# Gated linear attention heads: order of GpSimd's weight splits, 64-column score products, Silu later; 64 columns of v in attention's second kind

## The chip, the cores and the metric

The kernel runs on one core of one Trainium2 chip. The metric is the device time of one execution in microseconds (us); before the change the median of three runs is 2813.25 (2808.80 to 2813.52). Lower is better. Five engines work side by side: TensorE (PE; its weight loads are listed apart as PEld), VectorE (DVE), ScalarE (ACT), GpSimd (POOL) and SyncE (SP), which issues all DMAs. Each runs its own instruction list in order and waits on semaphores.

## The reference

Two decoder layers over 1024 tokens of width 1024, in float32. Layer 0 mixes tokens with two groups of softmax heads (the "first kind", 4 differential heads, and the "second kind", 8 dilated heads computed two at a time, each with 64 columns of v). Layer 1 mixes them with 4 gated linear attention heads. Each is followed by a SwiGLU feed-forward part. What matters here is the gated head:

```python
def gla(q, k, v, log_a):            # chunks of 64 in the reference; q, k: 128 wide, v: 256 wide
    def step(state, inp):
        qc, kc, vc, gc = inp
        b = jnp.cumsum(gc, axis=-2)
        diff = b[:, :, :, None, :] - b[:, :, None, :, :]
        decay = jnp.where(causal, jnp.exp(jnp.where(causal, diff, 0.0)), 0.0)
        attn = jnp.einsum('bhijk,bhjk->bhij', qc[:, :, :, None, :] * decay, kc)
        o = jnp.einsum('bhij,bhjv->bhiv', attn, vc) + jnp.einsum('bhik,bhkv->bhiv', qc * jnp.exp(b), state)
        ...                          # state = exp(b_last) * state + (kc * exp(b_last - b))^T vc
    ...
o = rmsnorm(gla(q, k, v, log_a), head_g) * silu(r)
```

## The kernel before

All large weight products are made of float32 values split in two: ScalarE rounds a raw unit of weights (128 x 1024) to `w_hi`, GpSimd subtracts to get `w_lo` ("a split", L511), and PE does 24 matmuls of 512 columns per unit: 16 with `w_hi`, then 8 with `w_lo`. Two slots of raw, high and low weights alternate; SyncE loads a raw slot when the split of its last unit is done, and ScalarE rounds into a high slot when PE has finished with it. PE may not begin the eight `w_lo` matmuls of a unit before its split is done.

**The gated heads** (`gated` on each engine) run one after another. The second half of the layer's input projection isn't finished when they begin: its units ("late units", `late(h, j)`, six per head, L809) are cut into pieces of single matmuls and placed by hand between the head's own work on PE. A head runs so:

- PE makes the gate values (L825), then late units 0 and 1 in one piece. Meanwhile ScalarE and VectorE turn the gates into their running sum `gb` (scans at L1720), within eight blocks of 128 tokens.
- The causal 128 x 128 score block of each of the eight token blocks is put together from a diagonal (j = 0) and seven levels (`LEVELS`). At level lv the block is cut into pieces of 2m tokens, m = 64 >> lv; queries of the later half of a piece meet keys of its earlier half. For each level GpSimd subtracts a reference value from `gb` (`differences`, L522; two buffers `g_dif`), ScalarE takes exponentials (L1240, L1241), VectorE multiplies the earlier halves with k (L1740) and the later halves with q (L1741) into `gx[lv % 2]`, and PE multiplies `gx` by itself, 128 x 128 for each of the eight blocks (L848). VectorE then copies the part that the level's mask allows from PSUM into `attnT` with two predicated copies of 512 columns (`masked`, L1732). The difference of level lv waits for the products of level lv - 2, which free its buffer.
- VectorE's list per level is: L1740, L1741, then the masked copy of the product one step back. After level 0 it also makes `qe` and `ke` (L1745, L1747). ScalarE's list at level 3 holds the copies of the turned `ke` (L1255), at level 4 the eviction of late unit 2 (L1204) and `w_hi` of late unit 4 (L1199).
- PE's list per level is: product, a piece of late unit 2 or 3, and at some levels transposes (v at L837, ke at L876). The pieces are 10, 6, 6, 2 + 4, 6, 6, 6 and 2 matmuls behind j = 0 to 7.
- GpSimd's list is: split 2, differences 0 and 1, split 3, differences 2 to 4, split 4, differences 5 and 6, split 5, and splits 0 and 1 of the next head. The last head has no late units 4 and 5 and so no split 4 between its differences.
- When all masks are done, the chunk products follow (L885, L891, L894): a serial pass over the eight blocks, with the state kept by VectorE (L1758) and each output read by ScalarE (L1274, L1275). Ahead of the first read ScalarE applies Silu to r (L1270) and then loads the table of Sqrt (L1065). At the end PE turns the output (L902), and VectorE multiplies it with Silu of r (L1777). After the last head ScalarE rounds six blocks of it to `h_hi` (L1061) and VectorE makes their low parts, for the output projection.

**Attention, second kind** (`weigh`, L740): for each of two heads c, PE multiplies the turned weights with all 128 columns of `v_tok` (both heads' v), into columns 128c to 128c + 127 of bank 6; ScalarE reads the 64 that belong to the head (L1143).

Of the kernel before, what the change touches and what calls it, by code (L numbers as in the profile page):

```python
# [11 lines left out]
P = 128  # L12
# [10 lines left out]
LEVELS = 7  # L23
# [24 lines left out]
def trunk_kernel(nc, xT, cT, weights, ada_w, ada_bT, norm_gT, lam_p, subln_g, w_g2, b_g2, head_g,  # L48
# [5 lines left out]
    with ctx:  # L54
# [277 lines left out]
        def _(sp):  # L332
# [111 lines left out]
            def gated():  # L444
# [9 lines left out]
                def begin(h):  # L454

                    sp.wait_ge(g_pred, 16 * h + 1)
                    for dst, src in ((wg2[0:C_RANK, :], w_g2), (bg2[:, :], b_g2)):
                        sp.dma_start(dst, src[h] if isinstance(h, int) else src[bass.ds(h, 1)].rearrange("u p n -> (u p) n")).then_inc(g_w, 16)
                    sp.dma_start(gq[:, 0:HALF], rows(h, 1).rearrange("p u n -> p (u n)")).then_inc(g_qk, 16)
                    sp.dma_start(gk[:, 0:HALF], rows(4 + h, 1).rearrange("p u n -> p (u n)")).then_inc(g_qk, 16)  # L460
                    late(h, 0)
                    late(h, 1)
# [43 lines left out]
        def _(pool):  # L506
# [41 lines left out]
            def head(h, last):  # L548
                late(h, 2)
                for lv in range(LEVELS):  # L550
                    differences(h, lv)
                    if lv == 1:
                        late(h, 3)
                    if lv == 4 and not last:
                        late(h, 4)
                if not last:
                    late(h, 5)
                    late(h + 1, 0)
                    late(h + 1, 1)
# [15 lines left out]
        def _(pe):  # L575
# [136 lines left out]
            def attention_block(kind, b, slot, last=False):  # L712
# [19 lines left out]
                def weigh(n):  # L732
# [4 lines left out]
                    for c in range(1 if kind == 0 else 2):  # L737
                        for kb in range(n + 1):

                            mm = pe.matmul(bank(6)[:, c * P:(c + 1) * P], wT[n % 2][c][:, kb, :],  # L740
                                           v_tok[:, kb, :], start=kb == 0, stop=kb == n)
# [71 lines left out]
            def gated():  # L813
# [7 lines left out]
                def head(h, last):  # L821
# [19 lines left out]
                    for j in range(LEVELS + 1):  # L841
                        pe.wait_ge(g_x, 8 * h + j + 1)

                        pe.wait_ge(g_pred, 16 * h + 2 * max(0, j - 1) + 1)
                        for n in range(8):
                            t = slice(n * P, (n + 1) * P)
                            a, b = (gx[:, (j - 1) % 2, t], gx[:, (j - 1) % 2, t]) if j else (gk[:, t], gq[:, t])
                            mm = pe.matmul(bank(2 * (j % 2) + n // 4)[:, (n % 4) * P:(n % 4 + 1) * P], a, b,  # L848
                                           start=True, stop=True)
                        mm.then_inc(g_s, 1)  # L850
                        if j == 0:
                            late(h, 2, 0, 10)
# [5 lines left out]
                        elif j < 3:  # L858
                            late(h, 2, 4 + 6 * j, 10 + 6 * j)
                        elif j == 3:  # L860
                            late(h, 2, 22, 24)
                            late(h, 3, 0, 4)
                        elif j < 7:
                            late(h, 3, 6 * j - 20, 6 * j - 14)
                        else:
                            late(h, 3, 22, 24)
# [11 lines left out]
                    pe.wait_ge(g_pred, 16 * h + 16 + 1)  # L878
# [111 lines left out]
        def _(a):  # L990
# [115 lines left out]
            def attention():  # L1106
# [7 lines left out]
                def block_(kind, b, slot, last):  # L1114
# [16 lines left out]
                    def output(n):  # L1131
# [8 lines left out]
                        else:  # L1140
                            a.wait_ge(w_done, 8 * b + n + 1 + 1)
                            for c in range(2):
                                op = a.activation(o_sb[:, n, 64 * c:64 * c + 64], bank(6)[:, 192 * c:192 * c + 64], ACT.Copy,  # L1143
# [63 lines left out]
            def gated():  # L1207
# [9 lines left out]
                def head(h, last):  # L1217
# [18 lines left out]
                    for lv in range(LEVELS):  # L1236
# [20 lines left out]
                        if lv == 4:  # L1257
# [10 lines left out]
                    a.drain()  # L1268
                    a.wait_ge(g_r, 16 * h + 16)
                    a.activation(gvr[:, :, :], gvr[:, :, :], ACT.Silu).then_inc(g_silu, 1)  # L1270
# [6 lines left out]
                    a.activation(ms, ms, ACT.Sqrt, bias=eps_c, scale=1.0 / C_DV).then_inc(g_root, 1)  # L1277
                    if last:
# [126 lines left out]
        def _(v):  # L1405
# [297 lines left out]
            def gated():  # L1703
# [4 lines left out]
                def head(h, last):  # L1708
# [16 lines left out]
                    def masked(j):  # L1725
# [4 lines left out]
                        mask = (j - 1) % (LEVELS + 1)  # L1730
                        for n in range(2):
                            v.copy_predicated(attnT[:, 4 * n:4 * n + 4, :],  # L1732
                                              masks[:, mask:mask + 1, :].broadcast_to([P, 4, P]),
                                              bank(2 * (j % 2) + n).rearrange("p (n i) -> p n i", i=P)).then_inc(g_pred, 1)
# [238 lines left out]
```

## Time and profile before

| | |
|---|---|
| median of 3 runs | 2813.25 us (2808.80 to 2813.52) |
| the profiled execution | 2814.57 us, of which 2812.8 us lie between its first and last instruction |
| PE busy | 2633.5 us, 94% of the span; PEld 2150.8 us |
| DVE, ACT, POOL busy | 1169.0, 1032.7, 1005.3 us |
| masked copies (L1732) | 64, 43.1 us in all |
| granted TensorE clock, mean | 0.971 of full speed |

A row of the timeline gives the start in us from the span's start, the duration, engine, line and operation, what it writes and reads, how many like instructions it merges, and in brackets the idle time of the engine ahead of it with what ended that. Ends of matmuls are modelled, so neighbours overlap by some 0.1 to 0.2 us. The heads begin at 1634.0 us and repeat every 81.7 us; the rows below are of head 0 (and of the last head where said), whose level part begins at 1646.66 with the diagonal's product.

### The profile page before, as it was taken

Reading aid. Unit: us, or ns where it says so; the run is one execution under the profiler, and the core shown is the slowest. Engines: PE = TensorE matmul, PEld = TensorE weight load, DVE = VectorE, ACT = ScalarE, POOL = GpSimd, SP = SyncE. Lnnn points to the kernel's source line nnn. Section 1 sums busy time; section 2 is a strip of 40 time slices with the busy share of each in tenths; the row PEclk is TensorE's granted clock in tenths of the full one; section 3 lists DMA queues with packets and bytes.
Section 4 is the critical chain, followed back from the end, with each engine's and each line's share of the span. In section 5 each row is a group of like instructions: output and inputs, shape, how many; then the busy total and the mean of one; then the engine's idle time right before and its main releaser. Section 6 shows DMA issues by size and latency. Waiting matters only on the chain.

```text
span 2812.8 us, 35068 instructions
## 1 busy us (share of the span) xinstructions
PE 2633.5 (94%) x12488; PEld 2150.8 (76%) x12488; DVE 1169.0 (42%) x1617; ACT 1032.7 (37%) x1676; POOL 1005.3 (36%) x436
## 2 busy tenths in 40 slices
PE   5999899989999999999999988887999999999997
PEld 3777777777788888888887777676768888888885
DVE  7476655441520154310556556556342015410045
ACT  3455543343432234322333245554443223422222
POOL 0111101004544444444444443332544444444443
PEclk9999999999999999999999989998999999999998
DMA  6233322234222222223237521111222322222223
GB/s 250 75 105 106 113 91 92 89 120 142 90 98 94 98 94 96 97 97 97 97 101 242 188 68 68 46 66 38 90 75 91 97 96 97 97 97 97 95 96 108
DMA packets 87907, 287.92 MB, mean 102 GB/s; under 512 B 9664, under 2 KB 9984, under 8 KB 87808
## 3 DMA queue, kind: packets, MB, share of 16 engines
q1 hardware_dynamic: 87808, 286.61, 30.2%
q8 instruction: 61, 1.00, 0.1%
q14 instruction: 38, 0.31, 0.0%
HBM read 268.75 MB, written 17.83 MB: 102 GB/s over the span
## 4 chain that ended last, share of the span: by engine, by line
PE 49%; issue 30%; POOL 10%; DVE 5%; ACT 2%; DMA 1%; DVEq 1%; SPq 1%; POOLq 0%; ACTq 0%
PE ps L592 10%; PE ps L596 10%; PE ps L593 10%; POOL w_lo L511 8%; PE ps L740 3%; PE ps L928 3%; PE ps L934 3%; PE ps L931 3%; PE ps L706 2%; PE ps L727 2%; DMA arena<-ada_w 1%; POOL ybuf L522 1%; POOL arena L522 1%; PE ps L809 1%; DMA w_raw<-weights 1%
## 5 line engine op out<-in xcount | busy, mean ns | idle before, releaser
L511 POOL TENSOR_TENSOR w_lo<-w_raw,w_hi 128x1024 fp32r<-128x1024 f32 x370 | 904.0, 2445 | 1741.3 <-ACT w_hi L998 938.2
L592 PE MATMUL ps<-h_hi,w_hi 128*128 128x512 f32 x2248 | 897.9, 399 | 29.6 <-DVE h_lo L1448 12.1
L593 PE MATMUL ps<-h_lo,w_hi 128*128 128x512 f32 x2248 | 884.1, 393 | 0.0
L596 PE MATMUL ps<-h_hi,w_lo 128*128 128x512 f32 x2248 | 558.0, 391 | 0.0
L998 ACT ACTIVATE w_hi<-w_raw 128x1024 fp32r<-128x1024 f32 x290 | 306.7, 1058 | 658.9 <-PE ps L596 362.7
L592 PEld LDWEIGHTS ps<-h_hi,w_hi 128*128 128x128 f32 x2248 | 426.5, 190 | 141.0 <-issue 23.6
L593 PEld LDWEIGHTS ps<-h_lo,w_hi 128*128 128x128 f32 x2248 | 427.6, 190 | 88.7 <-issue 2.9
L596 PEld LDWEIGHTS ps<-h_hi,w_lo 128*128 128x128 f32 x2248 | 424.4, 189 | 88.6
L1866 DVE TENSOR_TENSOR arena<-arena,ps 128x512 f32 (+1 forms) x88 | 60.6, 688 | 779.6 <-PE ps L596 779.6
L1881 DVE TENSOR_TENSOR a_lo<-arena,a_hi 128x512 fp32r<-128x512 f32 x88 | 205.4, 2334 | 206.9 <-ACT a_hi L1379 206.9
L1365 ACT ACTIVATE arena<-ps 128x512 f32<-128x512 f32 x88 | 52.7, 599 | 325.1 <-PE ps L596 325.1
L928 PE MATMUL ps<-a_hi,w_hi 128*128 128x512 f32 x672 | 167.0, 390 | 0.3
L934 PE MATMUL ps<-a_hi,w_lo 128*128 128x512 f32 x672 | 166.0, 389 | 0.0
L931 PE MATMUL ps<-a_lo,w_hi 128*128 128x512 f32 x672 | 166.0, 389 | 0.0
L928 PEld LDWEIGHTS ps<-a_hi,w_hi 128*128 128x128 f32 x672 | 125.9, 188 | 27.8 <-issue 1.9
L931 PEld LDWEIGHTS ps<-a_lo,w_hi 128*128 128x128 f32 x672 | 126.2, 188 | 26.2
L934 PEld LDWEIGHTS ps<-a_hi,w_lo 128*128 128x128 f32 x672 | 126.2, 188 | 26.1
L1128 ACT ACTIVATE pr_flat<-pr_flat,small 128x256 f32<-128x256 f32 (+7 forms) x128 | 98.3, 769 | 107.6 <-DVE small L1624 107.5
L740 PE MATMUL ps<-arena,wt_flat 128*128 128x128 f32 x864 | 111.0, 281 | 8.8 <-ACT wt_flat L1122 8.8
L740 PEld LDWEIGHTS ps<-arena,wt_flat 128*128 128x128 f32 x864 | 105.1, 198 | 10.4 <-ACT wt_flat L1122 10.4
L848 PE MATMUL ps<-arena 128*128 128x128 f32 x512 | 76.5, 312 | 38.8 <-DVEq L1742 38.6
L848 PEld LDWEIGHTS ps<-arena 128*128 128x128 f32 x512 | 71.7, 222 | 45.9 <-DVEq L1742 25.4
(197 smaller groups left out, 2606.1 us busy)
## 6 DMA issues: line engine op xcount, KB each, us to landing
w_raw<-weights SPq DMA_DIRECT2D x370, 512.0 KB, 3.5
arena<-ada_w SPq DMA_DIRECT2D x80, 512.0 KB, 3.6
arena<-ada_w SPq DMA_DIRECT2D x8, 1024.0 KB, 15.0
x<-xT SPq DMA_DIRECT2D x4, 2048.0 KB, 13.4
proj<-stage SPq DMA_DIRECT2D x12, 512.0 KB, 4.5
arena<-proj SPq DMA_DIRECT2D x8, 512.0 KB, 3.7
y_hi_d<-a_hi SPq DMA_DIRECT2D x7, 512.0 KB, 2.6
y_lo_d<-a_lo SPq DMA_DIRECT2D x7, 512.0 KB, 3.9
```

The costliest lines, as they stand in the source:

```text
L511: pool.tensor_tensor(w_lo[:, s, :], w_raw[:, s, :], w_hi[:, s, :].bitcast(f32), ALU.subtract).then_inc(lo_done, 1)
L592: pe.matmul(bank(b), w, high[:, k, :], start=k == 0, stop=False)
L593: pe.matmul(bank(b), w, low[:, k, :], start=False, stop=False)
L596: mm = pe.matmul(bank(b), w_lo[:, s, k * P:(k + 1) * P], high[:, k, :], start=False, stop=k == KB - 1)
L740: mm = pe.matmul(bank(6)[:, c * P:(c + 1) * P], wT[n % 2][c][:, kb, :], v_tok[:, kb, :], start=kb == 0, stop=kb == n)
L848: mm = pe.matmul(bank(2 * (j % 2) + n // 4)[:, (n % 4) * P:(n % 4 + 1) * P], a, b, start=True, stop=True)
L928: pe.matmul(bank(m), w_hi[:, slot, cols[m]], a_hi[:, s, :], start=first, stop=False)
L931: pe.matmul(bank(m), w_hi[:, slot, cols[m]], a_lo[:, s, :], start=False, stop=False)
L934: mm = pe.matmul(bank(m), w_lo[:, slot, cols[m]], a_hi[:, s, :], start=False, stop=False)
L998: a.activation(w_hi[:, slot, :], w_raw[:, slot, :], ACT.Copy).then_inc(hi_done, 1)
L1128: a.activation(pr[n % 2][:, c, 0:K], pr[n % 2][:, c, 0:K], ACT.Exp, bias=nmx[:, 2 * n + c:2 * n + c + 1], accum_out=rs[:, 2 * n + c:2 * n ...
L1881: v.tensor_tensor(a_lo[:, u % 2, :], act[:, u, :], a_hi[:, u % 2, :].bitcast(f32), ALU.subtract)\
```

## The change

1. GpSimd's list of a head becomes: split 2, differences 0 to 3, split 3, differences 4 to 6, split 4, split 5, and so on.
2. At levels 1 to 7 PE takes as moving operand only the 64 later-half columns of each block, so a product is 128 x 64 and all eight fit one bank; VectorE copies them with one predicated copy over the later-half columns of `attnT`, whose runs are of 64, 32, ... 1 elements. The diagonal is as before. `g_pred` counts 9 per head where it counted 16, and the waits follow.
3. The pieces of late units behind j = 0 to 7 become 16, 4, 4, 4, 4, 4, 4 and 8.
4. ScalarE evicts late unit 2 and makes `w_hi` of late unit 4 at level 3, behind the copies of the turned ke, where that stood at level 4.
5. ScalarE applies Silu to r after the last chunk read and the square root of the norms.
6. In attention's second kind a matmul moves 64 columns of v, and the two heads' outputs lie side by side in bank 6.

```diff
@@ gpsimd, head
                 late(h, 2)
                 for lv in range(LEVELS):
                     differences(h, lv)
-                    if lv == 1:
+                    if lv == 3:
                         late(h, 3)
-                    if lv == 4 and not last:
-                        late(h, 4)
                 if not last:
+                    late(h, 4)
                     late(h, 5)
@@ tensor, weigh
-                            mm = pe.matmul(bank(6)[:, c * P:(c + 1) * P], wT[n % 2][c][:, kb, :],
-                                           v_tok[:, kb, :], start=kb == 0, stop=kb == n)
+                            d = slice(0, P) if kind == 0 else slice(64 * c, 64 * c + 64)
+                            mm = pe.matmul(bank(6)[:, d], wT[n % 2][c][:, kb, :], v_tok[:, kb, d], start=kb == 0, stop=kb == n)
@@ tensor, gated, head
-                        pe.wait_ge(g_pred, 16 * h + 2 * max(0, j - 1) + 1)
+                        if j > 2:
+                            pe.wait_ge(g_pred, 9 * h + j + 1)
                         for n in range(8):
                             t = slice(n * P, (n + 1) * P)
-                            a, b = (gx[:, (j - 1) % 2, t], gx[:, (j - 1) % 2, t]) if j else (gk[:, t], gq[:, t])
-                            mm = pe.matmul(bank(2 * (j % 2) + n // 4)[:, (n % 4) * P:(n % 4 + 1) * P], a, b,
-                                           start=True, stop=True)
+                            if j:
+                                a = gx[:, (j - 1) % 2, t]
+                                mm = pe.matmul(bank(2 + j % 2)[:, n * 64:(n + 1) * 64], a,
+                                               a.rearrange("p (c u t) -> p c u t", u=2, t=128 >> j)[:, :, 1, :], start=True, stop=True)
+                            else:
+                                mm = pe.matmul(bank(n // 4)[:, (n % 4) * P:(n % 4 + 1) * P], gk[:, t], gq[:, t], start=True, stop=True)
                         mm.then_inc(g_s, 1)
                         if j == 0:
-                            late(h, 2, 0, 10)
+                            late(h, 2, 0, 16)
...
                         elif j < 3:
-                            late(h, 2, 4 + 6 * j, 10 + 6 * j)
-                        elif j == 3:
-                            late(h, 2, 22, 24)
-                            late(h, 3, 0, 4)
+                            late(h, 2, 12 + 4 * j, 16 + 4 * j)
                         elif j < 7:
-                            late(h, 3, 6 * j - 20, 6 * j - 14)
+                            late(h, 3, 4 * j - 12, 4 * j - 8)
                         else:
-                            late(h, 3, 22, 24)
+                            late(h, 3, 16, 24)
@@ scalar, output of the second kind
-                                op = a.activation(o_sb[:, n, 64 * c:64 * c + 64], bank(6)[:, 192 * c:192 * c + 64], ACT.Copy,
+                                op = a.activation(o_sb[:, n, 64 * c:64 * c + 64], bank(6)[:, 64 * c:64 * c + 64], ACT.Copy,
@@ scalar, gated, head
-                        if lv == 4:
+                        if lv == 3:
                             late_evict(h, 2, gvr[:, 0, HALF:S])
...
-                    a.drain()
-                    a.wait_ge(g_r, 16 * h + 16)
-                    a.activation(gvr[:, :, :], gvr[:, :, :], ACT.Silu).then_inc(g_silu, 1)
                     load_sqrt()
...
                     a.activation(ms, ms, ACT.Sqrt, bias=eps_c, scale=1.0 / C_DV).then_inc(g_root, 1)
+                    a.wait_ge(g_r, 16 * h + 16)
+                    a.activation(gvr[:, :, :], gvr[:, :, :], ACT.Silu).then_inc(g_silu, 1)
@@ vector, masked
-                        mask = (j - 1) % (LEVELS + 1)
-                        for n in range(2):
-                            v.copy_predicated(attnT[:, 4 * n:4 * n + 4, :],
-                                              masks[:, mask:mask + 1, :].broadcast_to([P, 4, P]),
-                                              bank(2 * (j % 2) + n).rearrange("p (n i) -> p n i", i=P)).then_inc(g_pred, 1)
+                        if j == 0:
...
+                        else:
+                            m = 128 >> j
+                            late_half = lambda t, n: t.rearrange("p n (c u t) -> p n c u t", u=2, t=m)[:, :, :, 1, :]
+                            v.copy_predicated(late_half(attnT, 8), late_half(masks[:, j - 1:j, :], 1).broadcast_to([P, 8, 64 // m, m]),
+                                              bank(2 + j % 2).rearrange("p (n c t) -> p n c t", n=8, t=m)).then_inc(g_pred, 1)
```

## Rows read from the trace of the kernel before

**Rows 1.** Stretches from:to: length, then busy PE, PEld, DVE, ACT, POOL, clock, DMA

```profile
1646.60:1691.90 45.30, 33.77 (x201) 29.67 (x201) 33.10 (x39) 18.57 (x30) 19.49 (x9) 0.85 0.10 36
1891.90:1932.00 40.10, 31.39 (x201) 27.43 (x200) 35.34 (x39) 18.42 (x30) 19.98 (x9) 0.91 0.15 53
```

**Rows 2.** PE's timeline, head 0: products of levels 1, 2, 3, 6, then chunk products

```profile
1656.91 3.78 PE L848 MATMUL ps<-arena 128*128 128x128 f32 x16 [5.14 <-DVEq L1742]
...
1664.08 2.05 PE L848 MATMUL ps<-arena 128*128 128x128 f32 x16 [1.03 <-DVEq L1742]
...
1667.35 2.04 PE L848 MATMUL ps<-arena 128*128 128x128 f32 x16
...
1682.56 3.78 PE L848 MATMUL ps<-arena 128*128 128x128 f32 x16 [4.25 <-DVEq L1742]
1685.99 2.59 PE L809 MATMUL ps<-h_hi,w_lo 128*128 128x512 f32 x6
1688.42 1.95 PE L848 MATMUL ps<-arena 128*128 128x128 f32 x16
...
1691.90 0.70 PE L885 MATMUL ps<-ybuf,arena 128*128 128x256 f32 x2 [1.07 <-DVE arena L1732]
...
1697.96 0.70 PE L891 MATMUL ps<-ybuf,arena 128*128 128x256 f32 x2 [1.13 <-ACT ybuf L1275]
```

**Rows 3.** GpSimd's timeline, head 0: split 3, split 4, difference of level 5

```profile
1653.48 2.79 POOL L511 TENSOR_TENSOR w_lo<-w_raw,w_hi 128x1024 fp32r<-128x1024 f32 x1
...
1675.16 2.38 POOL L511 TENSOR_TENSOR w_lo<-w_raw,w_hi 128x1024 fp32r<-128x1024 f32 x1 [5.98 <-ACT w_hi L1199]
1677.50 1.89 POOL L522 TENSOR_TENSOR ybuf<-arena 128x1024 f32<-128x1024 f32 x1
```

**Rows 4.** VectorE's timeline, head 0, from the second product of level 0

```profile
1653.99 2.84 DVE L1741 TENSOR_TENSOR arena<-arena 128x512 f32<-128x512 f32 x1
1657.01 2.96 DVE L1745 TENSOR_TENSOR arena<-arena 128x1024 f32<-128x1024 f32 x1 [0.19 <-issue]
...
1661.39 1.36 DVE L1732 COPY_PREDICATED arena<-masks,ps 128x512 f32<-128x512 uint8 x2 [0.28 <-issue]
...
1663.24 0.68 DVE L1741 TENSOR_TENSOR arena<-ybuf,arena 128x512 f32<-128x512 f32 x1
```

**Rows 5.** ScalarE's timeline, head 0: turned ke, Silu of r, next head's w_hi

```profile
1671.25 1.09 ACT L1255 ACTIVATE arena<-ps 128x512 f32<-128x512 f32 x2 [4.02 <-PE ps L876]
...
1692.55 1.28 ACT L1270 ACT_TABLE_LOAD   x1
1693.84 1.91 ACT L1270 ACTIVATE arena<-arena 128x2048 f32<-128x2048 f32 x1
...
1710.17 1.05 ACT L1199 ACTIVATE w_hi<-w_raw 128x1024 fp32r<-128x1024 f32 x1
```

**Rows 6.** The last head's timelines: levels 5 and 6, chunk products, h_hi

```profile
1921.83 2.82 POOL L511 TENSOR_TENSOR w_lo<-w_raw,w_hi 128x1024 fp32r<-128x1024 f32 x1
...
1922.34 2.85 DVE L1741 TENSOR_TENSOR arena<-ybuf,arena 128x512 f32<-128x512 f32 x1
...
1925.28 0.94 PE L848 MATMUL ps<-arena 128*128 128x128 f32 x6 [1.89 <-DVEq L1742]
...
1938.04 0.80 PE L891 MATMUL ps<-ybuf,arena 128*128 128x256 f32 x1 [3.14 <-ACT ybuf L1275]
...
1942.71 0.48 DVE L1758 SCALAR_TENSOR_TENSOR arena<-arena,small,ps 128x256 f32<-128x256 f32 x1 [2.08 <-PE ps L894]
...
1947.36 0.48 DVE L1758 SCALAR_TENSOR_TENSOR arena<-arena,small,ps 128x256 f32<-128x256 f32 x1 [0.81 <-PE ps L894]
...
1949.68 3.21 ACT L1061 ACTIVATE h_hi<-arena 128x512 fp32r<-128x512 f32 x6
```

**Rows 7.** PE's timeline elsewhere: late matmuls, passes of one column, of 128 columns

```profile
1644.85 1.98 PE L809 MATMUL ps<-h_hi,w_lo 128*128 128x512 f32 x8
...
30.08 1.84 PE L967 MATMUL ps<-ones,arena 128*128 128x1 f32 x16
...
580.83 3.81 PE L740 MATMUL ps<-arena,wt_flat 128*128 128x128 f32 x32 [0.90 <-ACT wt_flat L1122]
```

More of the change, by code:

```diff
@@ L454, in begin @@
                 def begin(h):
-                    sp.wait_ge(g_pred, 16 * h + 1)
+                    sp.wait_ge(g_pred, 9 * h + 1)
                     for dst, src in ((wg2[0:C_RANK, :], w_g2), (bg2[:, :], b_g2)):
@@ L877, in head @@
                                 mm.then_inc(g_kt, 1)
-                    pe.wait_ge(g_pred, 16 * h + 16 + 1)
+                    pe.wait_ge(g_pred, 9 * h + 9 + 1)
                     pe.wait_ge(g_ktr, 2 * h + 2)
@@ L1729, in masked @@
                         v.sem_inc(waited, 1)
-                        mask = (j - 1) % (LEVELS + 1)
-                        for n in range(2):
-                            v.copy_predicated(attnT[:, 4 * n:4 * n + 4, :],
-                                              masks[:, mask:mask + 1, :].broadcast_to([P, 4, P]),
-                                              bank(2 * (j % 2) + n).rearrange("p (n i) -> p n i", i=P)).then_inc(g_pred, 1)
+                        if j == 0:
+                            for n in range(2):
+                                v.copy_predicated(attnT[:, 4 * n:4 * n + 4, :],
+                                                  masks[:, LEVELS:LEVELS + 1, :].broadcast_to([P, 4, P]),
+                                                  bank(n).rearrange("p (n i) -> p n i", i=P)).then_inc(g_pred, 1)
+                        else:
[3 more added lines that the diff above has]
+                                              bank(2 + j % 2).rearrange("p (n c t) -> p n c t", n=8, t=m)).then_inc(g_pred, 1)
                     v.tensor_tensor(chunk(ke), chunk(gb)[:, :, P - 1:P].broadcast_to([P, 8, P]), chunk(gb), ALU.subtract).then_inc(g_ekd, 1)
```

## The prediction

> **What bounds the kernel now.** I read the slices of the page first: TensorE (PE) is busy nine tenths nearly everywhere, and the one long stretch at eight is that of the gated heads, some 75% of the way through. The table by stretches prices it [rows 1]: the level part of head 0, from its first score product to its first chunk product, takes 45.3 us with 33.8 of PE busy, at a mean granted clock of 0.85. The same part of the last head takes 40.1. PE's own timeline then says where head 0 loses it [rows 2]: idle 5.14 us ahead of level 1, 1.03 ahead of level 2, 4.25 ahead of level 6, 1.07 ahead of the chunk products, and 1.13 in the middle of those. After the two long gaps the 16 passes of a level product take 3.78 us, against 2.05 at level 2: half clock. So this stage is bound by the chain GpSimd difference, ScalarE exponentials, VectorE products, PE, and by the clock that PE loses in its gaps.
>
> What stands behind each gap is read from the other engines. Ahead of level 1, VectorE's second product takes 2.84 us where its equals take 0.68 [rows 4]; a weight split of GpSimd lies over it, 1653.48 to 1656.27 [rows 3], and the product ends 0.6 after the split. Ahead of level 6, GpSimd's fifth difference starts only at 1677.50, behind a split that waited 5.98 us for its w_hi (to 1675.16) [rows 3]; ScalarE, VectorE and PE all wait for that difference. The last head has no such split there, and is 5.2 us shorter.
>
> **GpSimd's order (gain).** Both splits move. Walking head 0 with the durations of the rows: without the split at 1653.48, the product of level 0 ends at 1653.99 + 0.68 = 1654.67, so level 1 starts at 1654.8, 2.1 early. VectorE's next work is unchanged (1657.01 to 1663.92, ending with a mask pair of 1.36 and two products [rows 4]), so level 2 starts at 1661.9, still 2.1 early. But now split (h,3) stands right behind the difference of level 3 (1661.9 to 1663.8), and catches VectorE's second product of level 2. The last head shows this pattern at level 5: split 2.82 at 1921.83, product 2.85 at 1922.34, PE idle 1.89 [rows 6]. That product ends at about 1667.4; level 3 starts where it did (1667.35), and **the first 2.1 us are given back**. Level 4 starts at 1671.1, 0.4 earlier than before, bounded by PE.
>
> ScalarE now has the eviction (0.6) and w_hi (1.0) of the next weights ahead of the exponentials of level 4, behind the copies of the turned ke (1671.25 before, now 1670.9) [rows 5]. So the exponentials end at 1674.5, and level 5 starts at 1675.9, 1.0 later than before. The difference of level 5 is long done by then: that of level 6 runs 1675.9 to 1677.8 with split (h,4) behind it, the pattern of rows 6 again, and level 6 starts at 1681.5 (1682.56 before).
>
> **Smaller late pieces (no PE time saved).** The 48 late matmuls of the level part are spread as 16, 4, 4, 4, 4, 4, 4, 8; one costs 0.227 us ((1.98 - 0.39)/7 [rows 7]). Levels 6 and 7 then take 16 x 0.112 + 4 x 0.227 = 2.7 and 1.8 + 8 x 0.227 = 3.6 us. With hand-over 0.1 the chunk products start at 1688.0 against 1691.90: **3.9 us saved per head at full clock**. The eight pieces after the last product also hide the last mask, so the 1.07 idle is gone.
>
> **64 columns (nothing).** In fp32 a matmul is two passes, each with its weight load. 32 passes of 128 columns took 3.81 us, (3.81 - 0.28)/31 = 0.114 each; 16 passes of one column took 1.84, (1.84 - 0.25)/15 = 0.106 [rows 7]. So 64 columns lie between 0.106 and 0.114; I take 0.112, near the 128 end, and between 0 and 0.1 us is saved on a product of 16. The same holds for attention's second kind: 576 passes, at most 576 x 0.008 = 4.6 us off PE, with a last pass that may end some 0.05 sooner for each of 32 outputs; I take 0. The output sits in other columns of the same bank: free.
>
> The Trainium skill (TensorE: Matmul & The Clock Gate, Back-to-back issue gap) puts the isolated gap at 134 cycles for 128 columns and about 60 for 64; by it a 64-column pass would cost half. The same page (LDWEIGHTS) gives a weight load the time of its 128 columns whatever moves. The one-column row stands with the second rule and against the first.
>
> **One masked copy for two.** A mask pair costs 1.36 [rows 4], one copy of 512 elements 0.73: 7 x 0.63 = 4.4 us off VectorE per head. In the walk it shortens levels 2 to 5 but then waits for GpSimd, so nothing of it is added. Strided runs down to one element are the unknown: VectorE's products at these strides cost 0.68 like the others, so I take 0.73; at twice that VectorE is back to the pair.
>
> **Silu behind the chunk products.** Before, 1.91 of Silu between two table loads of 1.28 stands between w_hi and the first read of a chunk [rows 5]; PE idles 1.13 for it [rows 2]. Moved, one table load stays ahead and the read starts at 1691.2, while PE needs it by 1692.9: 1.1 saved per head. At its new place, 1709.7 to 1712.9, it delays evictions and w_hi of the next head by 3.2; PE wants that w_hi at 1717.0 and has it at 1714.5 (1711.2 before [rows 5]), and VectorE wants Silu at 1714.7. Hidden, with 1.8 to spare. In the last head nothing hides it: h_hi is written from 1952.9 instead of 1949.68 [rows 6], VectorE's low parts follow, and the output projection starts 1.2 later. Against that the chunk gap of 3.14 [rows 6] shrinks by 2.0, and the half clock that followed it (three chunks of 0.48 + 2.08 = 2.56 us for 0.48 + 0.81 = 1.29 [rows 6]) may go: 3.8.
>
> **The sum at full clock.** Three heads x (3.9 + 1.1) = 15.0. Last head: its level part becomes the 41.3 us of the others against 40.1, -1.2; then +2.0 + 3.8 - 1.2: +3.4. Together 18.4 us.
>
> **The clock.** The new walk leaves PE idle 3.5 us ahead of level 2, 2.9 ahead of level 3, 2.1 ahead of 5 and 2.9 ahead of 6. Rows show a fall to half clock after 5.14, 4.25 and 3.14, and none after 1.03, 1.13 and 1.89; 2.9 and 3.5 lie where it can fall, and products of 64 columns keep PE's array less busy between them. A stretch at half clock ahead of level 2 costs little, since PE waits anyway. One over levels 3 or 6 costs what the rows show at level 6: 1682.56 to 1688.42 is 5.86 us, against 3.27 for the same work at full clock (1667.35 less 1664.08), 2.6. I take **one such stretch per head: 4 x 2.6 = 10.4**.
>
> **Forecast.** 18.4 - 10.4 = 8.0 us. The profiled execution took 2814.57 (span 2812.8), so 2806.5 for it; it lies 1.3 over the median, so 2805.2 for the median. 0.2% is 5.6 us, about what a measurement of this kernel can tell from no change.
>
> **Rivals.**
> 1. *No fall that costs.* All gaps under 3 us leave the clock alone: 18.4, 2794.8. For it: 1.89 did no harm. Against: 3.14 did. Chance 0.22.
> 2. *Half clock through the levels (slower).* Once fallen, PE fills its gaps with slow work and never regains the clock, with half-empty columns. A level then takes 3.43 (1682.56 to 1685.99) + 4 x 0.41 (1685.99 to 1688.42 for six) = 5.1 us, seven of them with both turnings (3.4) and four pieces more (1.7) end at 1695.6: 3.7 late, less 1.1 for Silu, 2.6 x 3; the last head 8.9 late and 1.2 at its end, less 2.0: 16, so 2829. It decides from 5.0 us per head: more half-clock delay than that on PE's path and the change loses. Chance 0.13, with partial forms from 2819.
> 3. *The clock falls in attention.* The last weighing of each second-kind head, 32 passes, takes 3.8 us and would take 7.0 at half clock; columns halve there too. Once in each of four heads: +13, so 2818. Nothing in the rows forces it. Chance 0.12.
> 4. *The masked copy costs its old pair or more* (short runs): levels 2 to 5 then lose 0.6 each where VectorE sets the pace, 2.5 per head, 10 in all; 2815. The change then doesn't do what it says. Chance 0.07.
> 5. *64 columns halve a pass.* 576 x 0.056 = 32 us off attention: 2773. This is what the first rule quoted above would bring. Chance 0.02.
> My forecast holds 0.44, its own range 2800 to 2810.
>
> **How the numbers follow.** Faster by over 0.2% (under 2807.6): most of the forecast (0.38), rivals 1 and 5: 0.62. Within: 0.06 of the forecast, most of 3 and 4: 0.23. Slower: rival 2 and the rest: 0.15. The range reaches from rival 1 with 2 us of its own to the top of rival 3: 2793 to 2818.
>
> **What would show it.** PE's timeline of head 0: idle of about 3.5, 2.9, 0, 2.1, 2.9 and 0 us ahead of levels 2 to 7, none ahead of the chunk products; two VectorE products near 2.8 us per head, at levels 2 and 5, beside a split; level products of 16 passes still 1.9 us; one masked copy of 0.73; no wait of PE for ScalarE in the chunks; L740 with its old time. The granted clock of each level part decides between forecast, 1 and 2. The prediction is wrong if the second split of the pair misses VectorE's product, if a pass gets cheaper with its columns, or if the half-clock stretches fall elsewhere.

## The result, and the profile after

| | median | runs | ratio to before, 95% interval |
|---|---|---|---|
| before, run beside it | 2812.63 us | 4 | |
| the changed kernel | 2836.74 us (2830.07 to 2839.46) | 4 | 1.0081 (1.0068 to 1.0093) |

The change makes the kernel 0.8% slower, some 23 us; 2805.2 was predicted, with a range of 2793 to 2818. The profiled execution of the changed kernel has a span of 2837.7 us. Ratios, here and below, are taken against runs of the kernel before made beside those of the kernel in question, so they can differ a little from a ratio of the medians; one execution of e3's ten ran at a mean granted clock of 0.56 (4393 us) and is left out of its ratio.

First the slices of the granted clock, in tenths of full speed (2.4 GHz; the only other level in these traces is half, 1.2 GHz); the second line is that of the changed kernel.

```profile
PEclk9999999999999999999999989998999999999998
```

```profile
PEclk8999999988999999999999988887999999999998
```

Eights have appeared in two places: in attention's second kind (the ninth and tenth slice), and all through the gated heads, where the last has a seven. The first slice differs too, as it does in e1 below, which is as fast as before. The stretch of the second kind, in both kernels (the first line is before; columns as in [rows 1]: length, busy times, clock, DMA share, GB/s):

```profile
350.00:680.00 330.00, 303.52 (x1847) 251.91 (x1848) 145.01 (x376) 132.91 (x310) 42.88 (x20) 0.96 0.31 109
```

```profile
350.00:680.00 330.00, 304.91 (x1768) 256.48 (x1767) 146.05 (x376) 125.45 (x299) 30.71 (x13) 0.89 0.30 103
```

A mean clock of 0.96 is about 330 x 0.04 / 0.5 = 26 us at half clock, 0.89 is 73 us; the granted clock in the two traces has 23.9 and 75.1 us. Following one and the same instruction through both traces, the outputs of the second kind (L1143) are 0.7 us late at their first, 4.3 after the first of the four pairs of heads, 7.2 after the second, 12.5 after the third and 20.5 at the end of the fourth. Then the feed-forward part runs at a constant +19.1. So **18.4 us are lost in the second kind**. Two half-clock stretches of 3.4 us each, at 1504 and 1542, bring it to +21.3 at the gated heads. Before and e1 (below) don't have these, but e7, which moves 128 columns in attention too, has one near 1509: what called them stayed open.

The gated heads of the changed kernel, level part of head 0 and of the last head (answering [rows 1]):

```profile
1667.99:1715.47 47.48, 39.09 (x201) 34.19 (x200) 33.51 (x31) 17.59 (x28) 19.98 (x9) 0.75 0.10 34
1914.40:1961.40 47.00, 38.91 (x201) 33.52 (x200) 33.95 (x31) 17.74 (x28) 19.99 (x9) 0.75 0.13 45
```

Head 0 takes 47.5 us where 45.3 were measured before. The walk has 41.3 for it at full clock, and 43.9 with the 2.6 that the forecast adds for the clock. The last head takes 47.0; it took 40.1 before, and the prediction has the same 41.3 for it. The mean clock is down to 0.75, from 0.85 and 0.91. One thing on numbers: what VectorE and GpSimd make at their level 0 is PE's product of level 1, and so on. PE's timeline shows the products and what stands ahead of them (answering [rows 2]):

```profile
1675.94 2.00 PE L849 MATMUL ps<-arena 128*128 128x64 f32 x16 [1.49 <-DVEq L1746]
...
1683.02 3.67 PE L849 MATMUL ps<-arena 128*128 128x64 f32 x16 [3.23 <-DVEq L1746]
1688.53 3.67 PE L849 MATMUL ps<-arena 128*128 128x64 f32 x16
...
1695.51 2.01 PE L849 MATMUL ps<-arena 128*128 128x64 f32 x16
1700.33 1.99 PE L849 MATMUL ps<-arena 128*128 128x64 f32 x16 [1.81 <-DVEq L1746]
1705.65 3.67 PE L849 MATMUL ps<-arena 128*128 128x64 f32 x16 [1.84 <-DVEq L1746]
1710.93 2.79 PE L849 MATMUL ps<-arena 128*128 128x64 f32 x16
1715.47 0.59 PE L885 MATMUL ps<-ybuf,arena 128*128 128x256 f32 x2
```

The diagonal starts at 1667.99, which is 21.33 later than before. Less that, levels 1, 2 and 3 start at 1654.6, 1661.7 and 1667.2; the walk had 1654.8, 1661.9 and 1667.4. From there on it fails: the products of levels 2, 3 and 6 run at half clock (3.67 us where levels 1, 4 and 5 take 2.0), and that of level 7 in part. Level 4 is 3.1 us behind the walk, level 6 2.8 and the chunk products 6.1: half of the loss comes from levels 2 and 3, half from levels 6 and 7.

What GpSimd and VectorE do is what was foretold (answering [rows 3, 4]):

```profile
1685.01 2.81 POOL L511 TENSOR_TENSOR w_lo<-w_raw,w_hi 128x1024 fp32r<-128x1024 f32 x1
...
1702.13 2.81 POOL L511 TENSOR_TENSOR w_lo<-w_raw,w_hi 128x1024 fp32r<-128x1024 f32 x1
```

```profile
1675.18 0.68 DVE L1745 TENSOR_TENSOR arena<-arena 128x512 f32<-128x512 f32 x1
...
1685.52 2.85 DVE L1745 TENSOR_TENSOR arena<-arena 128x512 f32<-128x512 f32 x1
...
1702.64 2.85 DVE L1745 TENSOR_TENSOR arena<-ybuf,arena 128x512 f32<-128x512 f32 x1
...
1709.47 1.30 DVE L1737 COPY_PREDICATED arena<-masks,ps 128x512 f32<-128x512 uint8 x1 [1.74 <-PE ps L849]
```

The second product of VectorE's level 0 is 0.68 again, and the two splits lie over its products of levels 2 and 5 (2.85 each).

### The profile page after: what moved, and what is told of

Its sections match the earlier page's. It is cut to its first block, busy times and chain, and to the rows that moved or that the text cites. A ratio compares the mean times of both kernels' runs of the same rounds, so it can differ in the third digit from the quotient of the medians.

```text
span 2837.7 us, 35026 instructions
## 1 busy us (share of the span) xinstructions
PE 2675.8 (94%) x12488; PEld 2188.8 (77%) x12488; DVE 1170.9 (41%) x1589; ACT 1034.5 (36%) x1677; POOL 1003.3 (35%) x436
## 4 chain that ended last, share of the span: by engine, by line
PE 55%; issue 26%; POOL 8%; DVE 5%; DVEq 2%; ACT 2%; DMA 1%; ACTq 1%; SPq 0%; POOLq 0%
PE ps L591 10%; PE ps L595 10%; PE ps L592 10%; POOL w_lo L511 7%; PE ps L740 4%; PE ps L808 3%; PE ps L928 3%; PE ps L931 3%; PE ps L934 3%; PE ps L705 2%; PE ps L726 2%; PE ps L849 2%; DVEq L1746 1%; DMA arena<-ada_w 1%; ACTq L1242 1%
## 5 line engine op out<-in xcount | busy, mean ns | idle before, releaser
L740 PE MATMUL ps<-arena,wt_flat 128*128 128x64 f32 (+1 forms) x864 | 123.3, 302 | 8.8 <-ACT wt_flat L1122 6.1
L740 PEld LDWEIGHTS ps<-arena,wt_flat 128*128 128x128 f32 x864 | 118.8, 219 | 10.9 <-ACT wt_flat L1122 8.3
L849 PE MATMUL ps<-arena 128*128 128x64 f32 x448 | 75.7, 339 | 33.2 <-DVEq L1746 33.2
```

The source lines that it names most:

```text
L740: mm = pe.matmul(bank(6)[:, d], wT[n % 2][c][:, kb, :], v_tok[:, kb, d], start=kb == 0, stop=kb == n)
L849: mm = pe.matmul(bank(2 + j % 2)[:, n * 64:(n + 1) * 64], a, a.rearrange("p (c u t) -> p c u t", u=2, t=128 >> j)[:, :, 1, :], start=True, ...
```

## The experiments

The prediction had allowed for a fall of the clock in either place, but as two separate and unlikely things. Theory A: the 64 columns are the cause in both: their passes take as long as before, but the clock is at half for more of the time. Its rivals: the loss is the gated heads' alone (B), or 64 columns are slow in another way (C).

**e1_attn128.** The changed kernel, with 128 columns of v in the second kind:

```diff
-    d = slice(0, P) if kind == 0 else slice(64 * c, 64 * c + 64)
-    mm = pe.matmul(bank(6)[:, d], wT[n % 2][c][:, kb, :], v_tok[:, kb, d], start=kb == 0, stop=kb == n)
+    mm = pe.matmul(bank(6)[:, c * P:(c + 1) * P], wT[n % 2][c][:, kb, :], v_tok[:, kb, :], start=kb == 0, stop=kb == n)
... (ScalarE reads columns 192 * c to 192 * c + 63 again)
```

> The changed kernel with attention's second kind moving 128 columns of v again, as before; the rest of the change stays. Theory A (the 64-column passes are as long as the 128-column ones, but PE falls to half clock and stays there in the second kind): the 18.4 us that the changed kernel is late by at the end of attention (its outputs L1143 drift from +0.7 to +20.5, the next layer part runs at +19.1) go, and only the gated part's own 3.7 us and the 2 us of two short half-clock stretches near 1504 and 1542 stay: 2815 to 2819. Rival B (the loss belongs to the gated heads and attention only shows it by chance of the clock): 2830 or more.

Measured 2813.84, ratio 1.0004 (0.9993 to 1.0014): 1.2 us under the range of theory A, and far from the 2830 of B, which is out. The two stretches near 1504 and 1542 went too. This part of the change costs 1.0081 - 1.0004, some 22 us.

**e2_attn64_only, e12_attn64_apart, e10_attn80_only, e3_attn96_only.** The kernel before with fewer columns of v alone. e2 is the diff of e1 the other way round. The others keep each head's outputs where they were before (the first kind keeps its 128 columns in all of them):

```diff
-    mm = pe.matmul(bank(6)[:, c * P:(c + 1) * P], wT[n % 2][c][:, kb, :], v_tok[:, kb, :], start=kb == 0, stop=kb == n)
+    # e12: i = slice(64 * c, 64 * c + 64), o = slice(192 * c, 192 * c + 64)
+    # e10: i = slice(48 * c, 48 * c + 80), o = slice(176 * c, 176 * c + 80)
+    # e3:  i = slice(32 * c, 32 * c + 96), o = slice(160 * c, 160 * c + 96)
+    mm = pe.matmul(bank(6)[:, o], wT[n % 2][c][:, kb, :], v_tok[:, kb, i], start=kb == 0, stop=kb == n)
```

> The kernel before with that one part alone: 64 columns of v in attention's second kind. Theory A: 2812.6 + 18 = 2829 to 2834, with the half-clock time of blocks 4 to 7 up from 24 us to some 80 us, and passes of L740 at 0.112 us start to start wherever the clock is granted in full. Rival B: 2812 to 2815.

> The kernel before with 96 columns of v moved in the second kind (the head's own 64 and 32 of its neighbour's), written to columns 0 to 95 and 160 to 255 of the same bank; the outputs read are the same. Theory A, in which it is the columns moved per pass that keep the clock: between the two, 2813 to 2822, with half-clock time between 24 and 80 us in the second kind. A rival C in which 64 columns are slow for another reason (the two outputs lying side by side in the bank, or narrow writes): no slower than before, 2812 to 2814, since here they lie apart; theory A may also give that, so the half-clock time decides.

> As e3_attn96_only, with 80 columns of v in attention's second kind. 96 columns cost nothing (ratio 1.0002) and 64 cost 15.8 us (ratio 1.006). If the clock falls once the columns moved in a stretch get too few, the loss sets in somewhere between: 2815 to 2826, with half-clock time in the second kind (350 to 680 us) over the 7 to 24 us of the kernels with 96 or 128, under the 55 to 75 of those with 64. If 64 is slow for being two outputs side by side in the bank: no loss, 2812 to 2815.

> As e2_attn64_only (64 columns of v in the second kind, ratio 1.006 to before), but each head's 64 outputs stay where they were before, at columns 0 to 63 and 192 to 255 of the bank, as in the runs with 80 and 96 columns, which cost nothing. If it is the 64 columns moved that lose the clock: 2826 to 2832 with 50 us or more at half clock between 350 and 680 us. If it was the two outputs side by side: 2811 to 2815.

| columns of v | median | ratio, 95% interval | from 350 to 680 us: mean clock, time at half clock |
|---|---|---|---|
| 64, side by side (e2) | 2829.84 | 1.0060 (1.0042 to 1.0077) | 0.92, 54.6 us |
| 64, apart (e12) | 2827.01 | 1.0050 (1.0031 to 1.0069) | 0.93, 44.4 us |
| 80 (e10) | 2812.70 | 1.0010 (0.9996 to 1.0023) | 0.98, 13.7 us |
| 96 (e3) | 2815.01 | 1.0002 (0.9992 to 1.0012) | 0.99, 6.8 us |

Kernels with 128 columns have 13.7 to 23.9 us at half clock there. e2 came out as theory A had it in time, with less half clock than the 80 us expected. e3 and e10 by themselves would have fitted C, since their outputs lie apart; e12 settles it: apart too, and as slow as e2. The place of the outputs is no matter, and C is out. A cost that grows with every column left away, which I had expected for 80, does not show in the median. But 80 is not clear of it: two of its ten runs took 2823.05 and 2824.52 at a clock of 0.966 and 0.967, the other eight 2809 to 2817 at 0.969 to 0.973, and its one stretch at half clock in the window lasts 13.7 us, where no trace with 128 columns has one over 6.8. How the clock is lost is seen at one place of the second kind, the last weighing of the first pair of heads, 32 passes, in e2 and in e10:

```profile
428.36 7.06 PE L741 MATMUL ps<-arena,wt_flat 128*128 128x64 f32 x32 [0.90 <-issue]
```

```profile
428.10 3.77 PE L742 MATMUL ps<-arena,wt_flat 128*128 128x80 f32 x32 [0.90 <-ACT wt_flat L1123]
```

The passes with fewer columns take nearly twice as long, (7.06 - 0.42)/31 = 0.214 us each, at half clock. Their clock had fallen before they began, at 426.4, in the transposes ahead of them; what differs up to there are two groups of 24 and 28 passes, of 64 columns in e2 and of 80 in e10, with the same idle times between (1.19 us the longest). Where the clock is full, 64 columns take 0.112 start to start in every trace, as 128 do, and at half clock both take 0.213. So a 64-column pass saves nothing. What it changes is that the clock is lost where it used to hold, and that it stays lost through the 64-column passes that follow: e2 stays at half clock for 13.7 and 10.2 us from 426 and 508 on, where the kernel before had 3.4 each, at 439 and 504.

**e4_attn128_lev128.** As e1, the level products at 128 columns too (the lines of before, with `g_pred` counting 16):

```diff
-    if j:
-        a = gx[:, (j - 1) % 2, t]
-        mm = pe.matmul(bank(2 + j % 2)[:, n * 64:(n + 1) * 64], a, a.rearrange("p (c u t) -> p c u t", u=2, t=128 >> j)[:, :, 1, :], start=True, stop=True)
+    a, b = (gx[:, (j - 1) % 2, t], gx[:, (j - 1) % 2, t]) if j else (gk[:, t], gq[:, t])
+    mm = pe.matmul(bank(2 * (j % 2) + n // 4)[:, (n % 4) * P:(n % 4 + 1) * P], a, b, start=True, stop=True)
```

> As e1_attn128, and the level products of the gated heads also move 128 columns again, with two masked copies per level as before; GpSimd's order, the late pieces, ScalarE's order and the place of Silu are those of the change. If the half clock in the level parts (37 of 45 us were spent in stretches that hold some) comes of the 64-column products: each head's level part is 2 to 4 us shorter than in e1_attn128, 2804 to 2811 in all. If it comes of PE's idle gaps, whatever the columns: within 2 us of e1_attn128.

Measured 2794.75, ratio 0.9933 (0.9913 to 0.9954): 19 us faster than before and 19 faster than e1, more than the 2 to 4 per head expected. So all of the change but its 64 columns (and their single copy, which e11 below shows to be worth nothing) is worth what the sum at full clock said, 18.4 us. That the two agree to a tenth, 2794.8, is luck: e4 isn't at full clock in its level parts. From the gates of head 1 to its first chunk product, e1 and then e4:

```profile
1711.10:1771.70 60.60, 52.86 (x255) 45.10 (x254) 41.88 (x41) 25.15 (x36) 26.20 (x12) 0.80 0.15 52
```

```profile
1710.00:1764.30 54.30, 46.21 (x255) 39.29 (x254) 43.22 (x48) 25.00 (x36) 26.18 (x12) 0.91 0.16 58
```

The same 255 passes keep PE busy 6.7 us longer in e1, and it takes 6.3 longer. VectorE, with two copies per level, does more in e4. Over the four heads these stretches have 85.3 us at half clock in e1 and 30.7 in e4, and e4's are 18.7 us shorter. The products of levels 2 and 3 in the two show what the columns do once the clock has fallen, e1 first:

```profile
1737.81 3.68 PE L849 MATMUL ps<-arena 128*128 128x64 f32 x16 [3.23 <-DVEq L1746]
1743.31 3.67 PE L849 MATMUL ps<-arena 128*128 128x64 f32 x16
```

```profile
1736.76 3.78 PE L847 MATMUL ps<-arena 128*128 128x128 f32 x16 [3.31 <-DVEq L1737]
1742.19 2.22 PE L847 MATMUL ps<-arena 128*128 128x128 f32 x16
```

Both lose the clock over the same gap; with 128 columns it is back for nearly all of level 3, with 64 it isn't before level 4.

**e8_lev64_filled.** As e1, with four matmuls of 512 columns that serve nothing behind the work of each of levels 3 to 6, so ahead of levels 4 to 7:

```diff
                         elif j < 7:
                             late(h, 3, 4 * j - 12, 4 * j - 8)
+                            if j > 2:
+                                for n in range(4):
+                                    pe.matmul(bank(0), h_hi[:, 0, 0:P], h_hi[:, 0, :], start=True, stop=True)
```

> As e1_attn128 (64-column level products, 2813.8), with more work on PE: four more matmuls of 512 columns behind each product of levels 3 to 6, into a bank that nobody reads until it is written again; 64 in all, 14.5 us at full clock. If e1 is slower than e4 by 19 us because 64 columns leave PE so little to do that it stays at half clock, the filler keeps the clock and the kernel gets faster although it does more: 2800 to 2810, with half-clock time of the level parts down from 17 to 24 us to about 10. If the columns cost their time in another way: 2814 plus up to 14.

Measured 2815.28, ratio 1.0009 (0.9999 to 1.0018), against 1.0004 for e1: no gain, and at the bottom of the other range (2814 plus up to 14). The half-clock time from gates to chunk products falls from 85 to 58 us over the four heads, and 14.5 us of added work cost 1.4, inside the intervals. Part of that work fell into gaps: PE's idle time ahead of levels 5 and 6 of head 1 goes from 1.69 and 2.35 us to 1.04 and 1.45. So the filler pays back about its own price; it doesn't bring the gain back. It stands behind level 3, whose product runs at half clock in all four heads (3.67 us), as in e1.

**e5_silu_only.** The kernel before, Silu behind the chunk products:

```diff
-    a.drain()
-    a.wait_ge(g_r, 16 * h + 16)
-    a.activation(gvr[:, :, :], gvr[:, :, :], ACT.Silu).then_inc(g_silu, 1)
     load_sqrt()
...
     a.activation(ms, ms, ACT.Sqrt, bias=eps_c, scale=1.0 / C_DV).then_inc(g_root, 1)
+    a.wait_ge(g_r, 16 * h + 16)
+    a.activation(gvr[:, :, :], gvr[:, :, :], ACT.Silu).then_inc(g_silu, 1)
```

> The kernel before with one part alone: Silu of r behind the chunk products. From the four traces so far, the stretch from a head's first chunk product to the next head's gates shrinks from 23.8 to 22.3 us (1.5 for each of three heads) and the rest after the last head's first chunk product from 880.7 to 875.9 (4.8): 9.3 us, 2805. My step had 1.1 per head and 4.6 at the end, 7.9. A rival: Silu at its new place holds back the next head, and half of it is given back: 2809.

Measured 2800.45, ratio 0.9950 (0.9934 to 0.9967): 13 us, more than 9.3. In its trace the chunks give 1.4 a head and the end 6.0, and the level parts of heads 1 and 2 are 1.6 and 1.8 shorter with 3.4 us less at half clock in each. That is 13.6 us; the profiled execution, the slowest of the four, also came to the heads 3.2 us late, through parts whose code is that of before. By the medians, two thirds of e4's gain come from this step alone.

**e6_split_order_before.** As e4, with GpSimd's list in its old order:

```diff
-                    if lv == 3:
+                    if lv == 1:
                         late(h, 3)
+                    if lv == 4 and not last:
+                        late(h, 4)
                 if not last:
-                    late(h, 4)
                     late(h, 5)
```

> As e4_attn128_lev128 (2794.8 with all products at 128 columns), with GpSimd's list in its order of before: split 3 behind difference 1, split 4 behind difference 4. If the order of the splits is what shortened the level parts (57.9 to 54.3): the fifth difference waits for split 4 again, level parts of heads 0 to 2 come back to 57 or 58, 2802 to 2805. If it was the smaller late pieces and the earlier w_hi: 2795 to 2797.

Measured 2799.11, ratio 0.9946 (0.9929 to 0.9963): 4 us over e4 by the medians, with intervals that overlap. Counted from the gates, as in the expectation, the level parts of heads 0 to 2 are 54 to 56 us long, not 57 to 58, and those of all four heads sum to 218.9 us where e4's sum to 218.5. So the trace shows no gain from the order of the splits. What the smaller late pieces and the earlier w_hi bring is the step from e5 (223.1 us) to e6. With that w_hi the split waits 4.19 us in head 1, where it waited 5.98 before. Since the intervals of e4, e5 and e6 overlap, the shares of the parts are rough.

**e7_splits_last.** As e4, with no split beside a product of VectorE:

```diff
                 for lv in range(LEVELS):
                     differences(h, lv)
-                    if lv == 3:
-                        late(h, 3)
+                pool.wait_ge(g_x, 8 * h + 8)
+                late(h, 3)
...
@@ scalar
-                        if lv == 3:
+                        if lv == 5:
                             late_evict(h, 2, gvr[:, 0, HALF:S])
```

> As e4_attn128_lev128, but no split lies beside any product of VectorE: splits 3 and 4 wait until the products of all levels of the head are done, and ScalarE's eviction and w_hi of late units 2 and 4 move from level 3 to level 5. By the walk of the rows each level is then paced by GpSimd's difference (1.9) and VectorE's two products behind it (1.3) with a hand-over, 3.3 us; the two products of 2.8 us per head become 0.7, and the 1.0 at level 5 goes: some 4 us less per head than e4, 2778 to 2782. Rival: PE's last eight late matmuls now wait for split 3, which starts only behind the last level, and ScalarE's w_hi of late unit 5 for the load behind that split: half is given back, 2786 to 2790.

Measured 2780.41, ratio 0.9883 (0.9866 to 0.9899), as expected, and 14 us under e4. Its parts from gates to chunk products sum to 196.2 us, 22 less than e4's, and 6 of these are given back behind them. The run moves two things, the splits and ScalarE's two steps, and doesn't say what each is worth. The walk holds: levels 5, 6 and 7 start 3.4, 3.2 and 2.9 us after one another, and VectorE's longest product of its levels 1 to 6 is 1.08. PE's products of levels 4 to 7:

```profile
1670.13 1.95 PE L847 MATMUL ps<-arena 128*128 128x128 f32 x16
1673.52 2.05 PE L847 MATMUL ps<-arena 128*128 128x128 f32 x16 [0.52 <-DVEq L1737]
1676.67 2.05 PE L847 MATMUL ps<-arena 128*128 128x128 f32 x16 [0.18 <-DVEq L1737]
1679.54 2.05 PE L847 MATMUL ps<-arena 128*128 128x128 f32 x16
```

**e9_splits_last_lev64 and e11_one_copy.** As e7: e9 with the 64-column level products and the single copy of the change, e11 with products of 128 and a single copy out of both banks.

```diff
-    bank(2 + j % 2).rearrange("p (n c t) -> p n c t", n=8, t=m)
+    late_half(ps[:, 1024 * (j % 2):1024 * (j % 2) + 1024].rearrange("p (n i) -> p n i", i=P), 8)     # e11
```

> As e7_splits_last (2780.4), with the 64-column level products and the single masked copy of the change. If 64 columns by themselves bring the half clock: level parts come back from 49 to 55 or more, 2795 to 2805. If they only do so together with gaps of 2 to 3 us, which e7 no longer has (its largest are 0.5 ahead of levels 5 to 7): 2780 to 2786.

> As e7_splits_last (2780.4), all products at 128 columns, but the single masked copy over the later halves, read out of the two banks. In the changed kernel's trace 20 of 28 such copies took 0.70 to 0.73 us and 8 took 1.3; the pair takes 1.35 to 1.45 with its hand-over. Each level is paced by GpSimd's difference and the two products behind it, and the masked copies run beside the difference: no change, 2779 to 2782. Rival: VectorE sets the pace, 0.6 for each of 5 levels and 4 heads, 12 us: 2768 to 2771.

Measured 2777.88, ratio 0.9876 (0.9859 to 0.9892), and 2778.43, ratio 0.9873 (0.9857 to 0.9890); e7 had 0.9883. All three are the same. The single copy is worth nothing beside GpSimd's difference. And **64 columns in the level products cost nothing once the later gaps are gone**: e9 and e11 differ in them alone, with 27.3 and 23.9 us at half clock from gates to chunk products. All three kernels move 128 columns in attention; 64 there were not tried with this order. One gap is left in each head, ahead of level 2. e9's head 1 loses the clock over it for one product, the first of these rows (levels 2 to 5):

```profile
1733.67 3.68 PE L849 MATMUL ps<-arena 128*128 128x64 f32 x16 [3.24 <-DVEq L1746]
1738.96 2.03 PE L849 MATMUL ps<-arena 128*128 128x64 f32 x16
1742.68 1.90 PE L849 MATMUL ps<-arena 128*128 128x64 f32 x16
1746.08 2.00 PE L849 MATMUL ps<-arena 128*128 128x64 f32 x16 [0.51 <-DVEq L1746]
```

These three are faster than both the kernel before and the changed one: 33 to 34 us, 1.2%, under the kernel before.

## Why the prediction was wrong, point by point

- **The step that failed is the clock, and in it one assumption**: that 64 columns are a side issue ("64 columns (nothing)"). So attention had no term for the clock at all, and the level parts one stretch per head as before, 4 x 2.6 = 10.4 us. The level parts lost 6.1 in head 0 alone, and e1 against e4 puts the level products' 64 columns at 19 to 20 us; attention's cost another 16 (e2) to 22 (the changed kernel against e1). The trace says the same: from gates to chunk products the changed kernel's heads have 92.2 us at half clock where e4's have 30.7, and attention 75.1 where e4's has 23.9.
- **Rival 3 came true, and rival 2 in part**, with 0.12 and 0.13 of chance. Rival 2 had the clock never come back; it did, at levels 4 and 5 of head 0. It was priced at 2829, 34 over the full-clock sum of 2794.8, and alone measured 2813.8 (e1), 19 over it: too high. Rival 3 was priced at 13 and measured 16 to 22: too low, since it counted the last weighing of each pair alone and the half clock outlasted it (27.3 us from 638 on in the fourth pair). What was missing is that both hang on the 64 columns. Had they been one rival, its time by those prices would have been 2829 + 13 = 2842; the changed kernel's 2837 lies 42 over e4. Treating them as independent also kept the high end at 2818.
- **A gap's length alone did not decide.** The walk leaves PE idle for 3.5 us ahead of level 2, yet rival 1 speaks of "All gaps under 3 us", and the forecast expects its costly stretch at level 3 or 6 alone. In head 0 PE idled 3.23, 1.81 and 1.84 us ahead of levels 2, 5 and 6 (3.5, 2.1 and 2.9 in the walk). The granted clock fell at 1682.1, in the first of these, and again at 1702.6, behind the product of level 5, with no gap over 1.81 since level 4; before, 1.89 did no harm [rows 6].
- **The sum at full clock came out by luck, its terms less so.** e4 measures 2794.8 where the sum says 2794.8, but in its trace the parts from gates to chunk products give 8.2 us (10.5 in the sum), what lies behind them 9.3 (7.9), and 2.8 come from ahead of the heads, where nothing was changed. Silu is 3 x 1.1 + 2.0 + 3.8 - 1.2 = 7.9 in the sum and 13 alone, since heads 1 and 2 keep the clock better too, and the order of the splits shows no gain in e6's trace.
- **Right: what GpSimd's order does, not what it is worth.** 2.1 us gained ahead of level 1 and given back by the split over VectorE's level 2; the pattern of [rows 6] at VectorE's levels 2 and 5. PE's levels 1 to 3 started within 0.2 us of the walk.
- **Right: the price of a pass.** 64 columns take 0.112 us at full clock, and 0.213 at half, in every trace that has them, as 128 do; rival 5 is out. The Trainium skill (TensorE: Matmul & The Clock Gate, LDWEIGHTS) gives a load of 128 columns 128 / 1.2 = 107 ns, and the 0.112 at full clock agrees. Its figure of about 60 cycles for an isolated matmul of up to 64 columns (same page, Back-to-back issue gap) did not apply to these passes.
- **Half right: the masked copy.** 20 of the 28 took 0.70 to 0.74 us, 8 took 1.3 (those of levels 6 and 7 in each head); rival 4 was wrong for five levels of seven. It costs nothing either way (e11).
- **Right in its mechanism: Silu.** PE waits 1.19 in the chunks of the last head for ScalarE, 3.14 before [rows 6], and not at all in head 0. The half clock after it is gone too: the last chunks follow one another at 0.48 + 0.81.

## What to carry to other kernels

Fewer columns per matmul were no gain here, since a pass with its weight load took 0.112 us either way, and they were a loss: look at the granted clock of the stretch, and if PE idles in it, keep the columns. Give one chance, not two, to mechanisms that share a cause. Where a chain runs through VectorE's two-input products, let GpSimd's long instructions start only when the last of them is done: here that, with ScalarE's two steps moved out of the same chain, was worth 14 us (e4 to e7), and it made the 64 columns of the level products harmless too.

## What the runs showed of the hardware that was not expected

- **In these runs the granted clock was lost behind passes of 64 columns where it held with more.** In the same place, with the same 0.90 us of idle ahead, 32 passes of 64 columns ran at half clock (7.06 us, e2) and 32 of 80 at full (3.77, e10); the clock had fallen 1.9 us ahead of them, behind groups of 64-column passes. The traces with 80, 96 and 128 columns have a mean of 0.96 to 0.99 through the second kind, those with 64 0.89 to 0.93; two of ten runs with 80 were some 10 us slower than its others, so whether 80 is free of the loss stays open. The Trainium skill (TensorE: Matmul & The Clock Gate, Part 1) says that the gate follows how busy PE has been. These runs don't contradict it, but PE's busy time in the profile doesn't tell the two cases apart: in the 14.6 us up to the place where e2's clock falls, 13.01 us are busy in e2 and 13.01 in e10, both at full clock.
- **It takes idle time too.** In the level parts, with gaps of 1.2 to 3.2 us ahead of levels 2, 5 and 6, 64 columns cost 19 us (e1, e4). With the gaps behind level 2 at 0.5 us or less they cost nothing (e9, e11).
- **A predicated copy of 512 elements costs by its runs only at the shortest.** Over runs of 64 down to 4 elements it took 0.70 to 0.73 us, over runs of two and of one 1.30 to 1.32 in the changed kernel and 1.31 to 1.35 in e9 and e11. It costs nothing here, since VectorE waits in those levels.
